# A two-block transformer kernel on one core: x's squares added on VectorE, two weights rounded ahead of the inverse roots, conditioning rows 17 to 48 placed further apart

**Profiler page.** The page is one execution under the profiler, slowest core; times in us unless marked ns, Lnnn a source line. Parts: engine busy times, 40 slices in busy tenths (PEclk is TensorE's granted clock), DMA queues, the critical chain, the costliest instruction groups (busy, mean ns, idle before and its releaser), DMA issues.

```text
span 2030.0 us, 23668 instructions
## 1 busy us (share of the span) xinstructions
PE 1938.0 (95%) x8832; PEld 1512.4 (74%) x8832; DVE 1210.8 (60%) x1777; ACT 909.5 (45%) x1517; POOL 103.8 (5%) x188
## 2 busy tenths in 40 slices
PE   5999999999989989999999899999999999999896
PEld 2878776656687868888888688887888887776585
DVE  4596756656485687677655445656553555445735
ACT  5543235565563552333333334434523665445642
POOL 1001100000000100111000000000011000000000
PEclk8999999999999999999999999999999999999998
DMA  8226710010203523355321643334442001003053
GB/s 312 86 74 219 244 63 11 1 53 0 94 2 120 192 84 113 135 181 174 107 73 57 233 161 129 114 124 141 155 135 73 32 32 42 22 21 136 1 176 124
DMA packets 62319, 215.60 MB, mean 106 GB/s; under 512 B 7152, under 2 KB 8304, under 8 KB 61952
## 3 DMA queue, kind: packets, MB, share of 16 engines
q1 hardware_dynamic: 42336, 140.62, 20.2%
q0 software_dynamic: 19872, 73.48, 10.0%
HBM read 176.78 MB, written 34.60 MB: 104 GB/s over the span
## 4 chain that ended last, share of the span: by engine, by line
PE 83%; DVE 7%; DMA 3%; ACT 3%; issue 3%; POOL 0%; SPq 0%; DVEq 0%; ACTq 0%; POOLq 0%
PE ps L1162 14%; PE ps L1164 14%; PE ps L1163 14%; PE ps L1308 9%; PE ps L1464 6%; PE ps L1466 6%; PE ps L1465 6%; PE ps L1284 3%; PE ps L1286 3%; DMA ada_next<-in_ada 2%; DMA w_raw<-in_weights 1%; PE ps L1249 1%; DVE w_lo L2045 1%; PE ps L1252 1%; PE ps L1171 1%
## 5 line engine op out<-in xcount | busy, mean ns | idle before, releaser
L1162 PE MATMUL ps<-h_hi,w_hi 128*128 128x512 f32 x832 | 336.4, 404 | 25.5 <-DVE h_lo L2045 14.2
L2045 DVE TENSOR_TENSOR w_lo<-w_raw,w_hi 128x1024 fp32r<-128x1024 f32 x139 | 169.8, 1224 | 270.8 <-ACT w_hi L1592 269.2
L1164 PE MATMUL ps<-h_hi,w_lo 128*128 128x512 f32 x832 | 327.3, 393 | 0.0
L1163 PE MATMUL ps<-h_lo,w_hi 128*128 128x512 f32 x832 | 327.1, 393 | 0.0
L1592 ACT ACTIVATE w_hi<-w_raw 128x1024 fp32r<-128x1024 f32 x140 | 147.4, 1056 | 248.9 <-DMA w_raw<-in_weights 247.2
L2169 DVE TENSOR_REDUCE mh<-ps 128x1 f32<-128x512 f32 (+1 forms) x224 | 140.2, 630 | 141.1 <-PE ps L1249 67.8
L1162 PEld LDWEIGHTS ps<-h_hi,w_hi 128*128 128x128 f32 x832 | 158.7, 191 | 62.1 <-DVE h_lo L2045 15.1
L1164 PEld LDWEIGHTS ps<-h_hi,w_lo 128*128 128x128 f32 x832 | 157.9, 190 | 34.4
L1163 PEld LDWEIGHTS ps<-h_lo,w_hi 128*128 128x128 f32 x832 | 158.2, 190 | 32.3 <-issue 1.4
L1162 PE MATMUL ps<-hid_hi,w_hi 128*128 128x512 f32 x352 | 138.1, 392 | 7.1 <-DVE hid_late_lo L2045 3.3
L1464 PE MATMUL ps<-t_hi,pair_S_r 128*128 128x512 f32 x352 | 137.1, 390 | 3.5 <-DVE pair_S_r L2045 2.6
(11 more groups left out here) (383 smaller groups left out, 3778.0 us busy)
## 6 DMA issues: line engine op xcount, KB each, us to landing
w_raw<-in_weights SPq DMA_DIRECT2D x140, 512.0 KB, 3.5
ada_next<-in_ada POOLq DMA_DIRECT2D x32, 512.0 KB, 5.5
ada_last<-in_ada POOLq DMA_DIRECT2D x24, 512.0 KB, 5.4
pair_gate<-in_weights SPq DMA_DIRECT2D x22, 512.0 KB, 3.6
pair_up<-in_weights SPq DMA_DIRECT2D x22, 512.0 KB, 4.6
ada_first<-in_ada SPq DMA_DIRECT2D x8, 1024.0 KB, 18.2
m_scratch<-y POOLq DMA_DIRECT2D x12, 512.0 KB, 6.0
hid_scratch<-hid_out POOLq DMA_DIRECT2D x22, 256.0 KB, 2.3
```

What stands on the lines that cost most here:

```text
L1162: e.matmul(o, w_hi[slot][:, tile_of(kw)], hi, start=start, stop=False, skip_group_check=skip)
L1163: e.matmul(o, w_hi[slot][:, tile_of(kw)], lo, start=False, stop=False, skip_group_check=skip)
L1164: return e.matmul(o, w_lo[slot][:, tile_of(kw)], hi, start=False, stop=stop, skip_group_check=skip)
L2045: return e.tensor_tensor(dst, src, hi.bitcast(F32), ALU.subtract)
```

**Old kernel.**

| what | value |
|---|---|
| median of 3 runs | 2034.93 us (2027.11 to 2038.03) |
| the profiled execution | 2031.87 us, its span 2030.0 us (1.87 us around it) |
| TensorE busy | 1938.0 us, 95% of the span |
| VectorE / ScalarE busy | 1210.8 us (60%) / 909.5 us (45%) |
| first projection matmul starts | 41.28 us after the span's start |
| DMA over the span | 215.6 MB, mean 106 GB/s; about 410 GB/s from 9 to 36 us |

**Task.**

```python
cond = jax.nn.silu(c)
mod = cond @ w_ada[l] + b_ada[l]                       # 6 x 1024 values: "conditioning"
sh1, sc1, g1, sh2, sc2, g2 = jnp.split(mod, 6, axis=-1)
h = modulate(rms_norm(x, norm_mix_g[l]), sh1, sc1)     # x * rsqrt(mean(x*x) + eps) * g * (1 + sc1) + sh1
proj = h @ w_in[l]                                     # 23 tiles of 128 columns
q_a, k_a, v_a, qk_m, v_m, o_m, gates = jnp.split(proj, splits, axis=-1)
y_attn = axial_gqa_attention(...)                      # heads normed and rotated first
y_mem = bidirectional_mlstm(...)                       # qk_m goes through a width-5 convolution and silu
x = x + g1 * (concatenate([y_attn, y_mem]) @ w_out[l])
...                                                    # a gated FFN, a final norm, then the second block
```

**Patch.**

1. **Squares.** ScalarE squares each x tile in one instruction of 128x1024. VectorE adds the squares of tiles 1 to 6 to those of tile 0, six adds of 128x1024, each waiting for the add before it and for its square. TensorE sums over channels twice for each token half: the seven added tiles, then tile 7. So 16 matmuls with the ones become 4. x's first DMA holds three tiles instead of two, the second two instead of three.
2. **Weights.** `w` 0 and 1 stand ahead of `xr`, `w` 2 and 3 after the first two `xn`. SP's DMAs follow: two weights, conditioning rows of k = 0, two weights, rows of k = 1 and so on. Both conditioning rows of k = 0 stand ahead of the first `xn`; `ada` 1 moves behind the first `h`.
3. **Rows.** Of the 32 conditioning rows on portions, 20 stood on the portions 67 to 86, one on each. Now 7 stand on 24 to 30 and one on 32, among the heads' rotations; 46, 52, 58 and 64 have one each instead of a pair; 66 to 90 have one on every second portion; 91, 95, 97, 101, 103, 107 and 112 follow.

In the diff the first `x_squares` is TensorE's, the line with `ACT.Square` ScalarE's, the last `x_squares` VectorE's.

```diff
-X_FIRST = (0, 7, 2, 5)
+X_FIRST = (0, 7, 3, 5)
...
-    places = (45, 46, 51, 52, 57, 58, 63, 64, *range(67, 87), 95, 101, 107, 112)
+    places = (24, 25, 26, 27, 28, 29, 30, 32, 46, 52, 58, 64, *range(66, 90, 2), 90, 91, 95, 97, 101, 103, 107, 112)
...
     for k in range(KT):
         p.add("xsq", k)
+    p.add("w", 0)
+    p.add("w", 1)
     for n in range(2):
         p.add("xr", n)
-    for i in range(FIRST):
-        p.add("w", i)
-    p.add("xn", 0)
     p.add("ada", 0)
     for k in range(KT):
         p.add("ada", KT + k)
         p.add("mix_scale", k)
+        if k == 0:
+            p.add("xn", 0)
         if k + 1 < KT:
             p.add("xn", k + 1)
-            p.add("ada", k + 1)
+            if k == 0:
+                p.add("w", 2)
+                p.add("w", 3)
+            else:
+                p.add("ada", k + 1)
         p.add("h", k)
+        if k == 0:
+            p.add("ada", 1)
         p.add("first", k)
...
             def x_squares(k):
-                if k == 0:
+                if k == KT - 2:
                     e.wait_ge(s["const_in"], 64)
-                for n in range(2):
-                    e.wait_ge(s["sq_made"], 2 * k + n + 1)
-                    e.matmul(ps[:, 6 + n, :], ones[:, :], sq[2 * k + n][:, :], start=(k == 0), stop=(k == KT - 1)).then_inc(s["acc_made"], 1)
+                    e.wait_ge(s["acc_made"], KT - 2)
+                    for n in range(2):
+                        e.matmul(ps[:, 6 + n, :], ones[:, :], sq[0][:, half_of(n)], start=True, stop=False)
+                elif k == KT - 1:
+                    e.wait_ge(s["sq_made"], KT)
+                    for n in range(2):
+                        e.matmul(ps[:, 6 + n, :], ones[:, :], sq[k][:, half_of(n)], start=False, stop=True).then_inc(s["acc_made"], 1)
...
-                for n in range(2):
-                    e.activation(sq[2 * k + n][:, :], xt[:, k, half_of(n)], ACT.Square).then_inc(s["sq_made"], 1)
+                e.activation(sq[k][:, :], xt[:, k, :], ACT.Square).then_inc(s["sq_made"], 1)
...
+            def x_squares(k):
+                if 0 < k < KT - 1:
+                    e.wait_ge(s["sq_made"], k + 1)
+                    if k > 1:
+                        e.wait_ge(s["acc_made"], k - 1)
+                    tt(sq[0][:, :], sq[0][:, :], sq[k][:, :], ALU.add).then_inc(s["acc_made"], 1)
...
-                for k0, k1 in ((0, 2), (2, 5), (5, 7), (7, 8)):
+                for k0, k1 in ((0, 3), (3, 5), (5, 7), (7, 8)):
...
-                for i in range(FIRST):
+                for i in range(2):
                     load_weights(i)
                 for k in range(KT):
+                    if k == 1:
+                        load_weights(2)
+                        load_weights(3)
```

More of the change, by code:

```diff
@@ L763, in build @@
         area = Area(32, 64)
-        sq = [area(f"sq{i}", [P, HT], F32) for i in range(2 * KT)]
+        sq = [area(f"sq{i}", [P, T], F32) for i in range(KT)]
         rstd = Area(157, 161)("rstd", [P, T], F32)
@@ L1082, in sums_before @@
         def sums_before(*step):
-            return 2 * before(step, "xsq") + before(step, "ws", "wout2") - before(step, "last2") + 2 * before(step, "x2")
+            return before(step, "xsq") + before(step, "ws", "wout2") - before(step, "last2") + 2 * before(step, "x2")
         def norm_no(*step):
@@ L1614, in x_squares @@
                     e.wait_ge(s[f"x_in{X_FIRST.index(k)}"], 16)
-                for n in range(2):
-                    e.activation(sq[2 * k + n][:, :], xt[:, k, half_of(n)], ACT.Square).then_inc(s["sq_made"], 1)
+                e.activation(sq[k][:, :], xt[:, k, :], ACT.Square).then_inc(s["sq_made"], 1)
             def inverse_root(r, bank, dst):
-                e.wait_ge(*((s["norm_mm"], r - 2) if r > 2 else (s["acc_made"], 2 * KT - 2 + r)))
+                e.wait_ge(*((s["norm_mm"], r - 2) if r > 2 else (s["acc_made"], KT - 2 + r)))
                 e.activation(dst[:, :], ps[:, bank, :], ACT.Ln, bias=col("eps"), scale=1.0 / D).then_inc(s["norm_ln"], 1)
@@ L2586, in y_tile @@
                 tt(t, t, xb[:, n, k, :], ALU.add).then_inc(s["y3_add"], 1)
-            work = {"start": start, "w": weights_low, "ada": ada, "mix_scale": mix_scale,
+            work = {"start": start, "w": weights_low, "ada": ada, "xsq": x_squares, "mix_scale": mix_scale,
                     "xn": x_normed, "h": h, "pads": pads, "conv": conv, "rln": head_roots, "rot": rotate_heads, "vprep": vprep, "klo": k_low, "qhi": q_copy, "qlo": q_low,
```

**Estimate beforehand.** TensorE, busy 95% of the span, was taken as the bound, its waits and slow clock at two places as movable. -7.1 (start) + 0.3 (rotations) - 8.5 (dense stretch) = -15.3: 2016.6 profiled, 2019.6 on the median, given as 2018, range 2011 to 2027.

**After the run.** Faster: a run takes 0.53% less time than it did.

The changed kernel takes 2019.59 us, the median of 7 runs (2018.4 to 2027.1), against 2031.65 for the kernel before in the same sitting (7 runs, 2024.67 to 2038.03). The ratio is 0.9947, with a 95% interval of 0.9931 to 0.9962. By the ratio that is 10.8 us less, by the medians 12.1. The forecast was 2018 us, and 15.3 less than before.

The account below looks back on a forecast made before the run.

Parts of the forecast that it names:

- When `rstd` is ready: Start: squares, six adds, four mostly slow sums, Ln and Exp put `rstd` at 28.9 us, bounds 25.9 and 29.3.
- The removal of twelve sums by itself gives nothing: Start: `rstd` at 28.9 against 28.8 us before; fewer sums only make room ahead of the roots.
- What stands behind `rstd`: Start: 5.3 us of work left before the first projection matmul, at 34.2, so 7.1 us earlier.
- Rival (b): The start doesn't pay: adds and cold sums cost more, or rows come late; 2024 to 2026 us, chance 0.08.
- After the first k: Early projection: k = 1 is ready with 1.5 us of slack, more from then on; nothing lost.
- Rows among the rotations: Heads' rotations: eight added rows, 10.2 us of VectorE work, cost between nothing and 2.4 us; 0.3 taken.
- Rival (d): Slower: VectorE becomes the bound among the heads' rotations; 2040 us, chance 0.05.
- The dense stretch: Rows on every second portion: 5.1 us of TensorE's waits and 3.4 us of slow clock go, 8.5 together.
- Rival (a): Rows' dense stretch keeps its waits, only the start pays; 2025 us, or 2028 from the median, chance 0.11.
- The sum at 253.5: First transposes for the heads' values, behind both changed places: forecast at 253.2 us, the summed gain being 15.3.
- Against (c): 95% of TensorE: Whole kernel: TensorE is busy 95% of the span, so the gain shouldn't be taken back later.
- rival (c): Gain taken back later: TensorE comes earlier to a place another engine sets; 2028 to 2033 us, chance 0.06.

Follow-up runs that it names:

- start_only: The kernel after, with rows 17 to 48 on the portions of the kernel before; ratio 0.9968.
- squares_only: The kernel after, with the order of the start and of the weights' DMAs of the kernel before; squares, adds, sums and row places stay new; ratio 0.9968.
- order_only: The kernel after, with the 16 sums, half squares and x's DMA split of the kernel before, and no adds; ratio 0.9927.
- warm: The kernel after, with 48 extra matmuls of 128 columns on the ones ahead of the sums; ratio 0.9917.
- no_row_loads: The kernel before, without loading 29 of the 32 rows (20 to 48), VectorE's work kept, so values are wrong; one run, span 2024.3 us.
- rows_only: The kernel before, with only the new places of rows 17 to 48; ratio 0.9962.
- pairs_warm: The kernel after, with three independent adds, ten sums, and extra matmuls, 26 ahead of the first sum and 28 behind the last; 2013.4 us, ratio 0.9898.
- pairs: The kernel after, with three independent adds (0+1, 2+3, 4+5) in place of six and ten sums; ratio 0.9920.

**Why the prediction was right, point by point.**

**The total** is right by 1.6 us on the median (2018 forecast, 2019.59) and inside its range, but part of that is luck. The gain was forecast at 15.3 and is 10.8, with an interval of 7.7 to 14.0, so the forecast gain lies outside it. The time fits as well as it does because the kernel before had a median of 2034.93 in the three runs shown and of 2031.65 in seven. Faster was right, though only just faster by more than 0.5%, the line that I drew: the interval of the ratio, 0.38% to 0.69% faster, lies on both sides of it.

**When `rstd` is ready**: 29.6 against 28.9. x and the squares came 0.2 later than worked out. The six adds took 7.88 us, 1.33 from one to the next, and ended at 21.33 against 21.0, so the 1.32 from a dependent pair of the same shape held to a hundredth. The four sums began 0.4 late and took 6.6 us, not the 6.4 with the clock rising in the last one. TensorE had done nothing before, and in this execution got the higher clock for none of them, which was named as a bound. In two other kernels with the same adds and sums the clock did rise in the last of them, and they took 5.7 us (start_only) and 5.2 (squares_only): the forecast's 6.4 lies inside what these sums take, and no run shows what decides it. The 1.4 for Ln and Exp behind the last sum measured 1.5; in the kernel before, by the forecast's own rows, it was 1.7.

**"The removal of twelve sums by itself gives nothing"**: borne out by order_only, which keeps the 32 records and is 1.1 earlier at the start, within the accuracy of about 1 us. This corrects a natural reading of the diff, in which the adds look like the gain. The Trainium skill, TensorE: Matmul & The Clock Gate, Part 1 on the HAM clock gate, says that activity is what releases the higher clock. The kernel warm shows the price of its absence here: 2.9 us for four sums.

**What stands behind `rstd`**: forecast 5.3, measured 34.88 − 29.56 = 5.3. The cover had 3.38 us of VectorE's waiting left over, forecast 3. squares_only puts the moved work at 7.1 us without the rest. Rival (b), an add of 2 us or late rows, didn't come up.

**After the first k**: no wait, as forecast. The stretch at the lower clock had three records more than before (15 against 12), which costs TensorE another 0.6 us and the prediction didn't have: the gain of 6.4 at the first matmul is 5.8 at the first head's sum.

**Rows among the rotations**: forecast 0.3 lost, measured nothing; the gain is 5.8 at the first and at the last of the five heads. Rival (d), VectorE as the bound, would have shown there; VectorE was busy for 34.2 of 40 us, and no more than 1.3 us went to waiting for a row.

**The dense stretch**: forecast 8.5, measured 9.2 between the last head's sum and the transposes. Of that 0.6, 2.4 and 2.8 came at the three waits, and 1.6 and 1.7 in the slow matmuls behind the second and the third, each within 0.4 of its term. no_row_loads shows the reason given, waiting for DMAs, to be the cause. Rival (a) is out.

**The sum at 253.5**: −15.0 against −15.3. The errors at the start (+0.7 and +0.6) and in the later stretches (−0.3 and −0.7) nearly cancel.

**What held only in part** is the step "Against (c): 95% of TensorE", by which the gain of this place reaches the end. Of 15.0 us 3.0 went again in the profiled executions, between 690 and 1150 us, and behind that nearly nothing. One place of loss can be seen. Where TensorE turns to the sum of the feed-forward's squares, VectorE works without a pause. Before, its last add ended 0.4 us ahead of TensorE's turn. The kernel before, timelines of VectorE and of TensorE:

```profile
706.14 0.69 DVE L2041 TENSOR_TENSOR acc<-acc,sq 128x512 f32<-128x512 f32 x1 [0.70 <-ACT sq L1855]
...
707.21 1.02 PE L1184 MATMUL ps<-acc,ones 128*128 128x512 f32 x2
```

And the kernel after:

```profile
691.65 0.69 DVE L2051 TENSOR_TENSOR acc<-acc,sq 128x512 f32<-128x512 f32 x1 [0.69 <-ACT sq L1865]
...
692.40 1.13 PE L1195 MATMUL ps<-acc,ones 128*128 128x512 f32 x2 [1.51 <-DVE acc L2051]
```

VectorE came 14.5 us earlier, TensorE without the wait would have come 16.3 earlier; 1.5 is given back here. That is rival (c) as it was put, TensorE earlier at a place that another engine sets, at a tenth of the gain. But 1.3 of the 16.3 isn't the change's: the kernel before had a granted clock of 0.79 from 608 to 616 us in its profiled execution, the kernel after 1.00. So the wait took about what that chance had given, and behind it the kernel is still 14.8 ahead. rows_only has the same wait (1.5) and none of the other seven kernels has it, so it isn't bound to the gain's size.

The 2.8 that go behind it have no one place. From this sum to the next one of `acc`, at 1280.07 in the kernel before and 1267.98 in the kernel after, the instructions are the same in all kernels. The kernel before took 572.9 us for them, the kernel after 575.6, and the other eight 573.2 to 578.8, the least in pairs_warm and warm, which gain most. Single stretches have a different granted clock from one profiled execution to the next. Windows from 690 on, TensorE alone, of the kernel after:

```profile
740.00:765.00 25.00, 22.39 (x92) 0.93 0.25 89
1148.00:1168.00 20.00, 19.05 (x83) 1.00 0.85 322
```

Of order_only:

```profile
690.00:710.00 20.00, 17.88 (x71) 0.95 0.40 139
740.00:765.00 25.00, 22.39 (x92) 0.93 0.21 66
1148.00:1168.00 20.00, 17.99 (x73) 0.91 0.81 300
```

Of pairs:

```profile
740.00:765.00 25.00, 22.39 (x99) 1.00 0.34 116
1148.00:1168.00 20.00, 19.54 (x87) 1.00 0.70 253
```

Such a stretch is worth about a microsecond or two each way, and single spans carry it: order_only is 1.4 ahead of the kernel after at the middle and 2.8 behind it at the end. That is why the ratios, not the spans, are the measure for the whole. By them a part of the gain at the middle goes again in four kernels (15.0, 9.6, 9.4 and 11.3 become 10.8, 7.7, 6.5 and 6.5 for after, rows_only, start_only and squares_only) and little in those that gain most (16.4, 18.3, 18.3 and 20.6 become 14.8, 16.3, 16.9 and 20.7). With intervals of 2.5 to 6 us on each side I can't say whether a part is lost systematically. What decides where the clock falls behind 690 us, and whether TensorE's arrival there matters, stays open.

**What to carry to other kernels.**

Where a chain of roots or a reduction gates the first matmul, look first at what the engines do behind the gate that doesn't need it: moving two roundings and two rows ahead of it was worth 7.1 us, while moving sums from TensorE to VectorE was worth nothing that could be told from the variation of about 1 us. Six dependent adds, one every 1.33 us, left TensorE idle until its four sums, which then ran mostly at the lower clock; kept busy ahead of them, it did them 2.9 us faster. A transfer with three buffers that is asked for at every 1.8 us portion makes its reader late even when the reader has time for the work; asking half as often gave 9 us back, 3.3 of it as clock. And when a gain is checked, compare the position of one same instruction in both traces, just behind the changed stretch, before looking at the total: here it said −15.0 against a forecast of −15.3, where the total of one run can be off by 3 either way.

**What the runs showed of the hardware that wasn't expected.**

- Four sums of 128x512 in full float32 (eight records) took 6.6, 5.7 and 5.2 us in three kernels in which TensorE had been idle from the start (after, start_only, squares_only), 3.6 to 3.7 behind other sums or idle-filling matmuls; a gap of 1.48 us between the filling and the sums didn't bring the lower clock back (warm).
- Behind waits of 2.04 and 2.62 us (before) and of 2.05 us (start_only) eight projection matmuls ran at the slow pace, 3.4 us. Behind waits of 1.55 us (start_only), 1.48 us (warm) and 0.48 us (before) the matmuls kept the fast pace.
- x's first tiles were squared from 10.12, 10.86, 11.42 or 11.78 us on in four of the six kernels with the same x DMAs: the landing of the first transfer alone moves a start by up to 1.7 us between executions.
- The mean granted clock of a whole run, 0.985 to 0.990 in the seven runs of the kernel after, goes with its span: 2025.3 us at 0.985, 2016.6 to 2018.0 at 0.988 to 0.990 in five, and 2019.6 at 0.987. Much of what differs from run to run of this kernel is its clock.
